# A diffusion step on eight cores: the filter network moved ahead of the row norm in the first stage, and five lower weight parts of the tail moved up behind the last gathered output

### What does this kernel compute?

```python
def _rmsnorm(x, g):
    return x * lax.rsqrt(jnp.mean(x * x, axis=-1, keepdims=True) + EPS) * g

def _hyena_filters(L, w1, b1, w2, b2, w3, freq):
    h = jnp.sin(freq * (emb @ w1 + b1))              # emb: (L, 33), hidden 64
    h = jnp.sin(freq * (h @ w2 + b2))
    h = (h @ w3).reshape(L, 2, HYENA_ORDER, D_HYENA) * decay
    fwd, bwd = h[:, 0], h[:, 1]
    return jnp.fft.rfft(two_sided(fwd, bwd), axis=0)  # order 2: two filters

def layer(x, c, ...):
    mod = silu(c) @ w_ada + b_ada                    # shift, scale, gate, twice
    h = _rmsnorm(x, norm1_g) * (1.0 + scale1) + shift1
    q, k, v, u_hy, gates = split(h @ w_in)
    ...                                              # attention, Hyena
    merged = g_attn * (o_attn @ w_br_attn) + g_hy * (o_hy @ w_br_hy)
    x = x + gate1 * (merged @ w_out)
    h2 = _rmsnorm(x, norm2_g) * (1.0 + scale2) + shift2
    x = x + gate2 * (square(relu(h2 @ w_up)) @ w_down)
    return _rmsnorm(x, final_g)
```

### Which lines change?

In the first stage, VectorE and ScalarE now go through the network and the pairs first. The loads come in another order. The squares' sums go to one bank, three groups of 32 rows, and are taken between the pairs; the roots come behind the third pair, and `rows` behind the first unit. All 16 modulation tiles stand behind the units 0 to 4, through eight buffers instead of twelve, and end in one bank of four groups of 32 rows, copied at once; the turn of the modulation moves from behind unit 1 to unit 5, and the norm from unit 4 to unit 6. In the tail, behind the last gathered output VectorE makes the lower parts of that step at once instead of after the next gather. The diff, cut to its core:

```diff
@@ -150,8 +150,10 @@
-    Q = 4
-    MOD_TILES, MOD_FREE, MOD_SLOTS = 16, 7, 12
+    MOD_TILES, MOD_ONCE, MOD_RING = 16, 4, 4
+    MODS_OF = {0: range(0, 4), 1: range(4, 7), 2: range(7, 10), 3: range(10, 13), 4: range(13, 16)}
+    MOD_TURN = 5
+    NORM_AT = 6
     UN, M, R = FILTER_UNITS, len(FILTER_UNITS), len(RUNS_OF)
     RUN_AT = [x for x, (_, part) in enumerate(RUNS_OF) if part != "even"] + [R]
     EVENS = [sum(part == "even" for _, part in RUNS_OF[:x]) for x in range(R + 1)]
...
@@ -166,14 +168,13 @@
-        ws_at = [st.place() + 4096 * s for s in range(3)] + [g.o_at, gap_at, ob_at, ob_at + 4096] + [
-            lo_at + 4096 * s for s in range(5)]
+        ws_at = [lo_at + 4096 * s for s in range(3)] + [gap_at] + [st.place() + 4096 * s for s in range(3)] + [g.o_at]
         st.sb("wsown", [P, 3, 2, 512])
         ws = [st.over(f"ws{s}", at, [P, 2, 512]) for s, at in enumerate(ws_at)]
+        assert ob_at + 4 * x_row <= st.place() and row_at + 2 * x_row <= h_at
+        sq_at = [ob_at + x_row * k for k in range(4)] + [g.o_at, st.place(), row_at, row_at + x_row]
         r = st.sb("r", [P, XW])
+        sq = [st.over(f"sq{k}", at, [P, XW]) for k, at in enumerate(sq_at)]
         wf = st.sb("wf", [P, 2 * FT])
         cond, silu = st.sb("cond", [P, KD]), st.sb("silu", [P, KD])
-        vec, fb, part = st.sb("vec", [P, 3]), st.sb("fb", [P, 2]), st.sb("part", [P, 1])
...
         @block.sync
-                if n >= MOD_SLOTS:
-                    sp.wait_ge(mod_mm, n - MOD_SLOTS + 1)
-                elif n == MOD_FREE:
+                if n == 0:
                     sp.wait_ge(net_mm, 2)
-                elif n == MOD_FREE + 1:
-                    sp.wait_ge(w3_sum, 2)
-                sp.dma_start(ws[n % MOD_SLOTS][:], g.d["w_mod1"][n]).then_inc(mod_in[n % MOD_SLOTS], 16)
+                elif n == MOD_ONCE:
+                    sp.wait_ge(sq_mm, 5)
+                elif n >= MOD_ONCE + MOD_RING:
+                    sp.wait_ge(mod_mm, n - MOD_RING + 1)
+                q, kk = mod_tile(n)
+                sp.dma_start(ws[mod_slot(n)][:], g.d["w_mod1"][q * (MOD_TILES // 4) + kk]).then_inc(mod_in[mod_slot(n)], 16)
...
             for dst, src in ((emb, g.d["emb"]), (w1, g.d["filt_w1"]), (vec, g.d["filt_vec"]), (w2, g.d["filt_w2"])):
                 sp.dma_start(dst[:], src).then_inc(net_in, 16)
+            load_w3(0)
             for dst, src in ((cond, g.d["cond_cols"]), (lam, g.d["lam"])):
                 sp.dma_start(dst[:], src).then_inc(cond_in, 16)
-            for k in range(KD):
-                sp.dma_start(x[k][:], g.d["xT"][k]).then_inc(x_in[k], 16)
-            sp.dma_start(w3_raw[:], g.d["filt_w3"]).then_inc(w3_in, 16)
-            for p in range(PAIRS):
-                sp.dma_start(decay[:, 2 * p:2 * p + 2], g.d["decay"][:, 2 * p:2 * p + 2]).then_inc(decay_in[p], 16)
+            load_decay(0)
             sp.dma_start(bias[:], g.d["hy_bias"]).then_inc(bias_in, 16)
-            for n in range(MOD_FREE):
+            for k in range(4):
+                load_x(k)
+            load_decay(1)
+            for k in range(4, KD):
+                load_x(k)
+            load_decay(2)
+            load_decay(3)
+            load_w3(1)
+            for n in range(MOD_ONCE):
                 load_mod(n)
             sp.dma_start(g.silu[:], g.d["cond_rows"]).then_inc(rows_in, 16)
             sp.dma_start(wf[:], g.d["wf"]).then_inc(wf_in, 16)
+            for n in range(MOD_ONCE, MOD_ONCE + MOD_RING):
+                load_mod(n)
             for dst, src in ((g.bada, g.d["b_ada"]), (g.n1, g.d["n1"]), (g.n2, g.d["n2"]), (g.fg, g.d["fg"]),
                              (g.subln, g.d["subln"]), (g.sel, g.d["sel"])):
                 sp.dma_start(dst[:], src).then_inc(late_in, 16)
             for o in range(2):
                 sp.dma_start(g.spec[o, 0, 0:1, 1, :], g.d["none"]).then_inc(nothing, 16)
-            for n in range(MOD_FREE, MOD_SLOTS):
-                load_mod(n)
             for dst, src in zip(g.consts, (g.d["conv"], g.d["mask_own"], g.d["q_cos"], g.d["q_sin"])):
                 sp.dma_start(dst[:], src).then_inc(g.const_in, 16)
-            for n in range(MOD_SLOTS, MOD_TILES):
+            for n in range(MOD_ONCE + MOD_RING, MOD_TILES):
                 load_mod(n)
...
@@ -353,11 +380,10 @@
-            pool.memset(part[:], 1.0 / 32).then_inc(made_const, 1)
-            pool.wait_ge(w3_in, 16)
+            pool.wait_ge(x_in[KD - 1], 16)
...
@@ -380,58 +406,67 @@
             def square_sum(k):
 
                 pe.wait_ge(squared, k + 1)
-                rows_ = slice(32 * (k % Q), 32 * (k % Q) + 32)
                 for i, (at, m) in enumerate(ROW_BANKS):
-                    mm = pe.matmul(late_bank[i][rows_, 0:m], g.ones[:, 0:32], sq[k][:, at:at + m], start=k < Q, stop=k >= Q)
+                    mm = pe.matmul(sum_bank[32 * i:32 * i + 32, 0:m], g.ones[:, 0:32], sq[k][:, at:at + m], start=k == 0,
+                                   stop=k == KD - 1)
                 mm.then_inc(sq_mm, 1)
 
             def token_sum():
 
-                pe.wait_ge(sq_out, len(ROW_BANKS))
+                pe.wait_ge(sq_out, 2)
+                pe.wait_ge(done, 2)
                 for n, (at, m) in enumerate(TILES):
-                    mm = pe.matmul(sum_bank[0:m, n:n + 1], r[:, at:at + m], part[:], start=True, stop=True)
+                    i = at // 512
+                    some = slice(0, 64) if i < 2 else slice(64, 96)
+                    mm = pe.matmul(bank[2][0:m, n:n + 1], rr[some, at % 512:at % 512 + m], part[some, i:i + 1], start=True,
+                                   stop=True)
                 mm.then_inc(summed, 1)
 
             def rows():
 
                 pe.wait_ge(rstd, 1)
+                pe.wait_ge(mixed, 2 * PAIRS)
                 for n, (at, m) in enumerate(TILES):
-                    mm = pe.matmul(bank[n // 4][:, at % 512:at % 512 + m], rt[0:m, n:n + 1].to_broadcast([m, P]),
+                    mm = pe.matmul(late_bank[n // 4][:, at % 512:at % 512 + m], rt[0:m, n:n + 1].to_broadcast([m, P]),
                                    g.ident[0:m, 0:m], start=True, stop=True)
                     if n % 4 == 3 or n == len(TILES) - 1:
                         mm.then_inc(rows_mm, 1)
 
-            def mod_unit(n):
-
-                q, kk = divmod(n, MOD_TILES // 4)
-                if n == 0:
+            def mod_units(some):
+
+                if 0 in some:
                     pe.wait_ge(silu_cols, 1)
-                if kk == 0 and q < NB:
-                    pe.wait_ge(rows_out, q + 1)
-                pe.wait_ge(mod_in[n % MOD_SLOTS], 16 * (n // MOD_SLOTS + 1))
+                for n in some:
...
+                    pe.wait_ge(mod_in[mod_slot(n)], mod_loaded(n))
                 for i in range(2):
-                    k = 2 * kk + i
-                    rows_ = slice(32 * (k % Q), 32 * (k % Q) + 32)
-                    mm = pe.matmul(mod_bank(q)[rows_, 0:512], silu[:, k:k + 1].to_broadcast([P, 32]), ws[n % MOD_SLOTS][:, i],
-                                   start=k < Q, stop=k >= Q)
-                mm.then_inc(mod_mm, 1)
+                    for n in some:
+                        q, kk = mod_tile(n)
+                        k = 2 * kk + i
+                        mm = pe.matmul(sum_bank[32 * q:32 * q + 32, 0:512], silu[:, k:k + 1].to_broadcast([P, 32]),
+                                       ws[mod_slot(n)][:, i], start=k == 0, stop=k == KD - 1)
+                        if i:
+                            mm.then_inc(mod_mm, 1)
 
             def mod_turn():
 
-                pe.wait_ge(mod_out, 4)
+                pe.wait_ge(mod_out, 1)
                 for n in range(16):
-                    mm = pe.matmul(sum_bank[:, n:n + 1], mod_row[:, n // 4, P * (n % 4):P * (n % 4 + 1)], part[:], start=True,
-                                   stop=True)
+                    mm = pe.matmul(sum_bank[:, n:n + 1], mod_row[:, P * (n % 4):P * (n % 4 + 1)], part[:, n // 4:n // 4 + 1],
+                                   start=True, stop=True)
                 mm.then_inc(mod_turned, 1)
 
...
             def half_taps(hp):
 
                 s, i = divmod(hp, 2)
                 o, p = divmod(s, PAIRS)
-                if o == 0 and hp < 2:
+                if hp == 0:
                     pe.wait_ge(w3_sum, 1)
+                    pe.wait_ge(net_h, 3)
+                elif hp == PAIRS:
+                    pe.wait_ge(net_h, 4)
                 elif hp == 2 * PAIRS:
                     pe.wait_ge(w3_sum, 2)
+                    pe.wait_ge(rows_out, len(ROW_BANKS))
                 if hp >= 2:
                     pe.wait_ge(mixed, hp - 1)
                 tile = slice((2 * p + i) * P, (2 * p + i + 1) * P)
@@ -452,7 +487,7 @@
                     if n >= NB:
                         evacuated(pe, n - NB)
                     else:
-                        pe.wait_ge(mod_out, n + 1)
+                        pe.wait_ge(var, 1)
                     for k, tile in some:
```

(196 more changed lines are left out.)

### What did one profiled run look like?

The page is one execution under the profiler, slowest core; times in us unless marked ns, Lnnn a source line. Parts: engine busy times, 40 slices in busy tenths (PEclk is TensorE's granted clock), DMA queues, the critical chain, the costliest instruction groups (busy, mean ns, idle before and its releaser), DMA issues. The chain is left out here.

```text
span 989.1 us, 13487 instructions; the slowest of 8 cores (980.4 to 989.1 us)
## 1 busy us (share of the span) xinstructions
PE 909.9 (92%) x5170; PEld 754.9 (76%) x5170; DVE 638.8 (65%) x976; ACT 358.5 (36%) x577; POOL 115.3 (12%) x156
## 2 busy tenths in 40 slices
PE   6879999998999989999999989999889986999995
PEld 2325447987888878888888867888669985999995
DVE  4678848869633476576557654886655358799642
ACT  5411524535334134333342333211111155676530
POOL 0344300121000000000000000341232000000000
PEclk9898999999999999999999966999999997999998
DMA  8952754896646342423341336796596776688821
GB/s 252 329 197 90 247 188 173 247 296 202 211 147 208 103 138 71 114 73 106 93 128 44 101 112 224 222 279 191 152 325 221 247 257 224 190 259 264 256 76 29
DMA packets 57783, 180.19 MB, mean 182 GB/s; under 512 B 8374, under 2 KB 13976, under 8 KB 57208
## 3 DMA queue, kind: packets, MB, share of 16 engines
q1 hardware_dynamic: 42904, 125.21, 39.7%
q0 software_dynamic: 14816, 54.12, 17.8%
HBM read 156.74 MB, written 17.67 MB: 176 GB/s over the span
## 5 line engine op out<-in xcount | busy, mean ns | idle before, releaser
L143 DVE TENSOR_TENSOR sequence_wlo<-sequence_raw,sequence_whi 128x1024 fp32r<-128x1024 f32 x52 | 62.9, 1218 | 49.3 <-ACT sequence_whi L138 49.3
L2153 DVE TENSOR_TENSOR tl_wlo<-hy_raw,tl_whi 128x1024 fp32r<-128x1024 f32 x72 | 86.5, 1219 | 5.7 <-ACT tl_whi L2100 5.7
L2100 ACT ACTIVATE tl_whi<-hy_raw 128x1024 fp32r<-128x1024 f32 x72 | 75.4, 1051 | 27.8 <-PE weights_b L113 15.9
L138 ACT ACTIVATE sequence_whi<-sequence_raw 128x1024 fp32r<-128x1024 f32 x52 | 54.5, 1057 | 75.2 <-PE own_u L104 44.0
L457 PE MATMUL st_b<-st_fold,st_tab 128*128 128x512 f32 x136 | 64.5, 626 | 7.8 <-POOL st_fold L348 5.3
L102 PE MATMUL at_proj<-sequence_whi,sequence_hhi 128*128 128x256 f32 x224 | 65.7, 293 | 4.3 <-DVE at_v L1495 4.3
L1462 DVE TENSOR_REDUCE at_nmax<-at_s 86x1 f32<-86x1280 f32 x32 | 46.2, 1481 | 29.9 <-PE at_s L1313 29.9
L1409 ACT ACTIVATE at_e<-at_s,at_nmax 86x1280 f32<-86x1280 f32 x32 | 42.3, 1321 | 59.2 <-DVE at_nmax L1462 59.2
L103 PE MATMUL at_proj<-sequence_wlo,sequence_hhi 128*128 128x256 f32 x224 | 63.3, 283 | 0.0
L104 PE MATMUL at_proj<-sequence_whi,sequence_hlo 128*128 128x256 f32 x224 | 63.2, 282 | 0.0
L457 PEld LDWEIGHTS st_b<-st_fold,st_tab 128*128 128x128 f32 x136 | 26.6, 201 | 43.1 <-issue 41.8
(11 more groups left out here) (300 smaller groups left out, 2314.6 us busy)
## 6 DMA issues: line engine op xcount, KB each, us to landing
hy_raw<-in_w_tail SPq DMA_DIRECT2D x84, 512.0 KB, 5.2
hy_tab<-in_hy_tab POOLq DMA_DIRECT2D x44, 512.0 KB, 5.6
sequence_raw<-in_w_inputs SPq DMA_DIRECT2D x36, 512.0 KB, 5.0
st_ws<-in_w_mod SPq DMA_DIRECT2D x16, 512.0 KB, 12.3
ip_wa<-in_w_adaT POOLq DMA_DIRECT2D x16, 512.0 KB, 6.8
sequence_raw<-in_w_kv SPq DMA_DIRECT2D x16, 512.0 KB, 4.3
at_wa<-in_w_adaT POOLq DMA_DIRECT2D x16, 512.0 KB, 4.6
s_spec<-st_ob SPq DMA_DIRECT2D x28, 256.0 KB, 2.5
```

Of the source, the lines that this page charges most:

```text
L138: act.activation(g.w_hi[:, j % SLOTS], g.raw[j % RAW][:], ACT.Copy).then_inc(g.hi_done, 1)
L143: pool.tensor_tensor(g.w_lo[:, j % SLOTS], g.raw[j % RAW][:], g.w_hi[:, j % SLOTS], ALU.subtract).then_inc(g.lo_done, 1)
L2100: act.activation(w_hi[(j - WHOLE) % SLOTS][:], raw[j % RAW][:], ACT.Copy).then_inc(hi_done, 1)
L2153: dve.tensor_tensor(w_lo[s][:], raw[j % RAW][:], w_hi[s][:], ALU.subtract).then_inc(lo_done, 1)
```

### How long did it take before?

| | before |
|---|---|
| median of 2 runs | 996.13 us (995.03 to 997.24) |
| profiled execution | 990.93 us |
| its span, slowest core | 989.1 us (cores 980.4 to 989.1 us) |
| mean granted clock of TensorE | 0.953 to 0.965 |
| busy: TensorE, VectorE, ScalarE, GpSimd | 909.9, 638.8, 358.5, 115.3 us |
| DMA | 180.19 MB, mean 182 GB/s |

### What did the forecast say?

First-stage TensorE units were taken to wait for the filter's folds, then TensorE to be the limit; the tail waited for lower parts, gathers and squares. 996 - 5 (first stage) - 4 (tail) = 987 us, range 979 to 994 us.

### What happened to the run time?

Run time went up by 1.3%.

The changed kernel is slower: the ratio to the kernel before is 1.0126, with a 95% interval of 1.008 to 1.0172, which is 12.5 us of 995.47 us (the median of before in this comparison). Forecast were 987 us.

The account below looks back on a forecast made before the run.

Parts of the forecast that it names:

- the first stage gain 5 us: First stage: 14 - 8.4 - 1 = about 5 us gained, which the projections behind it, paced by TensorE, should pass on.
- The rival named for the other side: First stage: TensorE idling, low clock, late small loads and modulation ring lose some 8 us; kernel 1000 us; no separate chance.
- The lead of the pairs: First stage: first pair of taps some 14 us earlier, pairs keep their length, first filter unit starts near 49 us.
- The work that moved among the units: First stage: twelve modulation tiles, formerly hidden beside the pairs, cost 5.8 us among TensorE's units, from 1.92 us for four.
- The broadcast of the row norm: First stage: the row broadcast, now among TensorE's units, costs 2.6 us more.
- 1 us of slow clock: First stage: some slow clock at the start of TensorE's units takes 1 us off the gain.
- The tail: Output projections: lower parts made in VectorE's idle time free the gathers 4 to 5 us sooner; put at 4 us.

### Why was the prediction wrong?

**The main cause is a queue, and the prediction had not looked at it.** It had the first stage gain 5 us and pass them on, and put nothing for the stores. In the changed kernel SyncE holds eight modulation loads that wait for TensorE's modulation products, and behind them, in order, all stores of the spectra. With five output tiles VectorE stands 13.7 us waiting for the first store and TensorE 9.7 us behind it, and from 90 to 100 us the granted clock of that core is 0.52. With the loads moved between the stores and nothing else, the kernel went from 1.0126 of before to 0.9986 in separate comparisons, and from 1014.78 to 1002.10 us beside each other on one chip (10.0 us where executions with an equally low clock are set beside each other). So the queue is worth some 10 to 14 us, and without it the kernel is as fast as before. The end of the first stage moved 10.2 us earlier by it, of the 16.6 us by which the change had delayed it. The other 6.4 us come of what stands below, and the tail makes up for most of them. Holding the stores in the kernel before, without any other edit, cost 0.4% with a pause of 4.9 us and 1.1% with one of 11.3 us. The rival named for the other side (late loads, a low clock, 1000 us) pointed at loads; the changed kernel waited 0.17 us for them on core 4, and what came late were stores.

**The lead of the pairs was right in kind and too large.** The forecast had the first pair of filter tiles 14 us earlier and the pairs no longer than before, so the first filter unit at 49 us. VectorE's first product of the pairs did come at 22.04 us, 14.9 us earlier, but the unit came at 54.77 us (62.97 us before on the same core; 7.9 us earlier on the mean of the cores): GpSimd stood in its wait for the last input tile and then issued five table loads before the first fold (VectorE waited 4.7 us for it), and VectorE waited 4.5 us for ScalarE's sigmoid, which stood behind the sums of the squares. With the fold put ahead and the sigmoid taken a pair later the unit started at 48.92 us, 14.2 us earlier on the mean.

**The work that moved among the units was undersized.** The forecast took 5.8 us for twelve modulation tiles, a quarter of 1.92 us for each. A group of three tiles takes the same 1.92 us as one of four, and all sixteen in five groups take 9.6 us where 1.92 us stood among the units before: 7.7 us more. The broadcast of the row norm cost 2.5 us (2.6 forecast). Waits for the tiles came on top, 4.0 us with the fold put ahead and 5.6 us with the stores freed alone, since eight buffers hold half of the sixteen tiles and the rest load only as products free them. A lead of 14.2 us less 7.7, 2.5 and 4.0 us leaves nothing, and with the fold ahead and the stores freed the stage ended at 169.1 us against 168.8 us before. So the step that failed is the gain of 5 us for the first stage, a lead of 14 us less 8.4 us of moved work and 1 us of slow clock: it is 0 even with the stores freed and the fold ahead, and in the kernel as changed the stage ended 16.6 us later.

**The tail was right.** Forecast were 4 us from lower parts made while VectorE idles; with this edit alone the kernel took 0.9936 of before (6.4 us, interval 1.8 to 11), and the stretch from the first output projection to the up projection fell from 34.8 to 29.7 us. It is hidden in the total: +16.6 us at the end of the first stage and -4.6 us in the tail make +12.0 us, near the 12.5 us measured.

**The granted clock has a share that stays open.** In the profiled execution of the changed kernel cores 0, 1, 4 and 5 are granted 0.81 for about 150 us from 110 to 130 us on, the others 1.00 for most of that time. One stretch after another, core 4 and then core 6:

```profile
130.00:140.00 10.00, 10.00 (x21) 4.25 (x20) 5.92 (x7) 5.30 (x6) 1.16 (x3) 0.81 0.97 330
150.00:160.00 10.00, 10.00 (x29) 5.97 (x28) 3.01 (x5) 1.84 (x2) 0.00 (x0) 0.81 0.35 124
200.00:210.00 10.00, 10.00 (x42) 8.36 (x41) 7.32 (x12) 3.23 (x5) 1.94 (x3) 0.81 0.83 267
```

```profile
130.00:140.00 10.00, 10.00 (x24) 4.37 (x24) 7.82 (x9) 6.56 (x8) 1.61 (x3) 1.00 0.98 313
150.00:160.00 10.00, 10.00 (x31) 5.63 (x30) 2.53 (x4) 2.50 (x6) 0.00 (x0) 1.00 0.54 189
200.00:210.00 10.00, 10.00 (x74) 9.68 (x73) 8.78 (x16) 6.29 (x12) 3.34 (x5) 1.00 0.81 254
```

The columns are the stretch, its length, busy time with counts of TensorE, its weight loads, VectorE, ScalarE and GpSimd, the granted clock, the DMA share and GB/s. The counts of a pair of rows aren't of the same products, as core 4 is behind, so the price is read from a whole stretch: from their first product on the own rows to the first of the attention these four cores take 187 to 189 us, the others 182 to 184 us. Cores under a mean clock of 0.94, mostly in pairs, stood in ten of the fourteen executions of the changed kernel, and in none of ten with its stores freed on another chip; but on a third chip they stood in four of four of the changed kernel, in five of ten with its stores freed and in ten of thirteen of the kernel before. The first stage without the tail's edit lost 1.2% with no core under 0.94. So a few us of the 12.5 may be theirs; that the change brings them is not shown.

### What carries over to other kernels?

Before a load that waits for an engine's progress is put on a queue, read what stands behind it on that queue: in-order issue turns one ring's wait into the wait of everything later, and the price shows only where the buffers that it should have emptied run out. A lead won on the critical chain is worth the lead less the work that had been hidden beside that chain, at the price of the group it now runs in, and less the waits of the buffers given up for it. When two edits go together, time each alone: here a gain of some 5 us in the tail was hidden under a loss of 17 us in the first stage.

### What did the runs show of the hardware?

- The granted clock has a level of 0.81 beside 1.00 and 0.50 (2.4 and 1.2 GHz), and it was granted to pairs of cores (0 and 1, 4 and 5) while their neighbours on the same die had 1.00, for about 150 us and then no longer, with TensorE as busy as before (on core 4, 9.8 of 10 us at 0.81 from 240 us and 9.7 of 10 us at 1.00 from 270 us). The Trainium skill, "TensorE: Matmul & The Clock Gate", section "Seeing it yourself", tells of a peak-current limit that takes a whole die to 13/16, 81.2%. The level agrees with this trace; the extent doesn't, and the measurement decides.
- Twelve records of a modulation product that uses 32 columns took 1.92 us, and so did sixteen: here the fourth group of 32 columns was free beside three. By the Trainium skill, "TensorEngine Tiling (Array Packing)", section "Key Properties", tiles of the array work independently and in parallel; the trace agrees.
- The longest wait of TensorE isn't the price of what causes it: with the stores held in the kernel before, the stage ended 9.6 us later with a pause of 4.9 us and the kernel 4.2 us later; with a pause of 11.3 us the stage ended 14.9 us later and the kernel 11 us.
